# Query and key slabs of the first layer woven into one row of memory and windowed attention pairs, and a new order of weight and mask work on GpSimd in the second layer

## The edit

In the first layer the projection stage keeps 4 slabs (two memory queries, two values). Then one woven row follows: 8 memory pairs, then 24 windowed pairs. Steps 0 to 7 take two query and two key slabs, 12 matmuls a step; steps 8 to 23 take the other four query slabs, 6 matmuls a step, all in one accumulator, since the other accumulator's bank takes transposes; the last eight steps take single input tiles of the output projection. In both layers GpSimd now makes its w_lo split at the head of a step, before the chore, and the chores of the row's first tile wait for the first accumulator only. In the second layer the parts of the output projection in the last eight steps come in another order.

```diff
@@ plan
-    proj(10, 2, 1)
-    out[-1].queries = (0, 1, 2, 4)
+    proj(2, 2, 1)
+    out[-1].queries = (0,)
+    out[-1].woven = True
+    att(nt=2, blocks=m_blocks, bias=None, sink=None, qt=0, kt=0, group=1, y=6, layer=0)
+    out[-1].woven = True
+    slabs(2 * 2, UP)
     att(nt=6, blocks=a_blocks, bias="alibi", sink=0, qt=0, kt=6, group=3, y=0, layer=0)
-    att(nt=2, blocks=m_blocks, bias=None, sink=None, qt=8, kt=0, group=1, y=6, layer=0)
-    tail(2, 1, 0, False, (3, 1))
+    out[-1].woven = True
+    slabs(4, UP)
+    tail(2, 1, 0, False, (3, 1), woven=True)
@@ which slab, and which split, belongs to a step
-        OUT_PARTS = {24: [(0, 6), (0, 7)], 25: [(0, 0), (0, 1)], 26: [(0, 2)], 27: [(1, 6), (1, 7)], 28: [(1, 0)],
-                     29: [(1, 1)], 30: [(1, 2)], 31: [(0, 3)]}
+        OUT_FIRST = {24: [(0, 0)], 25: [(0, 1)], 26: [(0, 2)], 27: [(0, 6)], 28: [(0, 7)], 31: [(0, 3)]}
+        def woven_slab(a, p):
+            first, u, n = a.slab0 // 2, p.at // 4, p.at % 4
+            if u >= W_TILES:
+                return None
+            if u < 2 or not shares_keys(a):
+                return first + u, n // 2, range(n % 2 * DT // 2, (n % 2 + 1) * DT // 2), n // 2
+            return first + 2 + (u - 2) // 2, u % 2, range(n * DT // 4, (n + 1) * DT // 4), 0
+        def shares_keys(a):
+            return stages[stages.index(a) + 1].group > 1
+        def out_pair(a):
+            return a.slab0 // 2 + (4 if shares_keys(a) else W_TILES)
+        def woven_splits(a, p):
+            first, u, n = a.slab0 // 2, p.at // 4, p.at % 4
+            if n < 2:
+                if u == 1 or (u <= W_TILES and u and not shares_keys(a)):
+                    return [(first + u, 1, n)]
+                return [(out_pair(a), 1, n)] if u == W_TILES else []
+            if u >= W_TILES:
+                return []
+            if not shares_keys(a) or u == 0:
+                return [(first + u + 1, 0, n - 2)]
+            return [(first + 2 + (u - 1) // 2, 1 - u % 2, n - 2)]
+        OUT_PARTS = {24: [(0, 0), (0, 1)], 25: [(0, 2)], 26: [(0, 6), (0, 7)], 27: [(1, 0), (1, 1)], 28: [(1, 2)],
+                     29: [(1, 6)], 30: [(1, 7)], 31: [(0, 3)]}
@@ GpSimd, attend_woven
-                for s in range(RING):
-                    pool.wait_ge(acc_free[s], first)
+                pool.wait_ge(acc_free[0], first)
                 for n in (0, 1, 2):
                     chores[a][n](0)
+                pool.wait_ge(acc_free[1], first)
                 stream(a.slab0 + 2)
                 pool.wait_ge(val_kept, a.val0)
                 for p in row:
                     u, n = p.at // 4, p.at % 4
+                    for q, s, part in woven_splits(a, p):
+                        split_lo(q, s, UP, (part,))
                     if p.at + 4 < len(row):
                         then = row[p.at + 4]
                         if then.st is b and n < 2:
-                            pool.wait_ge(acc_free[n], first + then.tile + 1)
+                            if then.tile < 2 or not shares_keys(a):
+                                pool.wait_ge(acc_free[n], first + then.tile + 1)
+                            elif n == 0:
+                                pool.wait_ge(acc_free[then.tile % 2], first + 2 + (then.tile - 2) // 2 + 1)
                         chores[then.st][n](then.tile)
-                    if n < 2 and 1 <= u <= W_TILES:
-                        split_lo(first + u, 1, UP, (n,))
-                    if n >= 2 and u < W_TILES:
-                        split_lo(first + u + 1, 0, UP, (n - 2,))
@@ ScalarE, one step of the row
                         if p.back(1).exists:
                             turned_woven(p.back(1))
                         probs(p, 1)
+                        if p.back(1).exists:
+                            spread(p.back(1))
+                        if p.back(2).exists:
+                            move_y(p.back(2))
                         if p.back(3).exists:
                             y_hi(p.back(3))
                         split_woven(p)
@@ TensorE, transposes of a pair (banks 4 and 2 where there is a sink)
+                    if p.st.sink is not None:
+                        pe.wait_ge(acc_free[1], st.slab0 // 2 + 2)
                     for j, (col, n, _) in enumerate(p.c["chunks"]):
                         for h in range(2):
+                            if p.st.sink is not None:
+                                to = bank(4 - 2 * h)[0:n, j * P:(j + 1) * P]
+                            else:
+                                to = bank(4)[0:n, (2 * h + j) * P:(2 * h + j + 1) * P]
@@ TensorE, the slab part of a step
-                    q, s, half = st.slab0 // 2 + u, n // 2, n % 2
-                    if half:
-                        second_half(q, s)
-                    else:
-                        begin(q, s)
-                    products(q, s, range(half * DT // 2, (half + 1) * DT // 2), h_hi[st.h], h_lo[st.h], 0, DT - 1)
+                    q, s, tiles, at = woven_slab(st, p)
+                    if tiles[0] == 0:
+                        begin(q, s)
+                        if s != at or (shares_keys(st) and p.at >= 8):
+                            pe.wait_ge(acc_free[1 - s], q + s)
+                    if tiles[0] == DT // 2:
+                        second_half(q, s)
+                    products(s, at, tiles, h_hi[st.h], h_lo[st.h], 0, DT - 1)
@@ TensorE, after the last step
-                    out_parts([(1, 3)])
+                    if not shares_keys(st):
+                        out_parts([(1, 3)])
                     values(last.back(1))
                     values(last)
-                    out_parts([(0, 4), (1, 4), (0, 5), (1, 5)])
+                    if shares_keys(st):
+                        out_parts([(0, 4)] + [(1, k) for k in (0, 1, 2, 6, 7, 3)])
+                    else:
+                        out_parts([(0, 4)])
+                    out_parts([(1, 4), (0, 5), (1, 5)])
@@ VectorE, one step of the row
                         scores(p)
+                        if p.back(1).exists:
+                            invert(p.back(1))
                         evict_woven(p)
```

More of the change, by code:

```diff
@@ L672, in _ @@
                     for i in range(st.nt):
-                        stream(st.slab0 + 4 + 2 * i)
+                        if st.group == 1:
+                            stream(st.slab0 + 4 + 2 * i)
+                        elif i % 2 == 0:
+                            stream(st.slab0 + 4 + i)
                         if i + 2 < st.nt:
@@ L760, in stage_k @@
                     elif st.woven:
-                        src, kt = ring_tiles(st, i)[1], t
+                        src, kt = ring_tiles(st, i // st.group)[1], t
                     else:
@@ L837, in attend_woven @@
                     y_lo_of(p.st, p.tile, p.b)
-                streamed(2 * (first + W_TILES) + 2)
+                streamed(2 * out_pair(a) + 2)
             def attend(st, nxt, nv):
@@ L1076, in attend @@
             def attend(st):
-                off = 1 if st.sink is None else 0
                 def probs(p, h):
@@ L1082, in probs @@
                     act.wait_ge(max_ready, 2 * p.count + h + 1)
-                    s_h = s_sb[0:p.nq, p.slot, h, off:p.n + 1]
+                    s_h = s_sb[0:p.nq, p.slot, h, (1 if st.sink is None else 0):p.n + 1]
                     src, sign = s_h, -1.0
@@ L1140, in spread @@
                 def spread(p):
-                    if st.summed:
+                    if p.st.summed:
                         return
+                    if p.row and p.back(2).exists and p.back(2).st.summed:
+                        act.wait_ge(y_ready, p.count - 1)
                     act.wait_ge(inv_ready, p.kept + 1)
@@ L1193, in turned_woven @@
                     act.wait_ge(pt_done, 2 * p.count + 2)
-                    act.wait_ge(pv_done, p.count - 1)
+                    if counted(p.count - 1):
+                        act.wait_ge(pv_done, p.count - 1)
+                    if p.st.sink is not None:
+                        n = len(p.c["chunks"])
+                        for h in range(2):
+                            last = nc.scalar.activation(
+                                p_t[:, p.slot, h, 0:n, :],
+                                bank(4 - 2 * h)[:, 0:n * P].rearrange("p (c n) -> p c n", n=P), ACT.Copy)
+                        last.then_inc(pt_ready[0], 1)
+                        return
                     nc.scalar.activation(p_t[:, p.slot, :, 0:2, :], bank(4).rearrange("p (h c n) -> p h c n", h=2, n=P),
@@ L1198, in split_woven @@
                 def split_woven(p):
[L1199 to L1203, removed]
+                    for q, s, part in woven_splits(st, p):
+                        split_hi(q, s, UP, (part,))
                 if st.woven:
@@ L1215, in attend @@
                     turned_woven(last)
-                    for k in (2, 1, 0):
-                        y_hi(last.back(k))
+                    spread(last)
```

(72 more changed lines are left out.)

## The program it belongs to

```python
def first_block(x, mem, ...):
    mem_n = rmsnorm(mem, norm_mem)
    for i in range(2):
        h = rmsnorm(x, norm_mix[i])
        mkv = mem_n @ w_mem_kv[i]            # keys and values of 4 memory heads, 256 memory tokens
        if i == 0:
            q, k, v, qm = split(h @ w_in_a)  # 12 query heads, 4 key/value heads (groups of 3)
            y_tok = windowed_gqa(q, k, v, sink_a)      # |t-s| <= 128, ALiBi, one sink logit per head
        else:
            q, k, v, qm = split(h @ w_in_b)  # 12 query, 12 key/value heads
            y_tok = neighbourhood_attn(q, k, v, rpb_b) # 2-D window with a relative position bias
        y_mem = memory_attn(qm, mk, mv)      # dense, 4 heads
        x = x + concatenate([y_tok, y_mem]) @ w_out[i]
        x = x + swiglu_ffn(rmsnorm(x, norm_ffn[i]))
    return rmsnorm(x, norm_final)
# then second_block: a delta-rule layer and a sliding-window layer, not touched
```

## Where the time went without the edit

| | |
|---|---|
| time, median of 3 runs | 2651.76 us (2647.85 to 2651.86) |
| profiled execution: time, span | 2646.34 us, 2644.6 us |
| TensorE busy over the span | 2541.5 us (96%), mean granted clock 0.981 |
| first layer: first scores, last projection matmul before them | 121.39 us, 120.17 us |
| first layer: scores of the memory pairs, period | 192.61, 195.00, 197.46, 199.93 us: 2.45 us |
| first layer: first matmul of the output projection | 209.57 us, after 3.19 us idle |
| second layer: first scores, end of the steps | 676.26 us, about 840 us |
| second layer: a memory step with 12 slab matmuls | scores at 700.80, 705.76, 710.71 us: 4.95 us |
| second layer: wait of the first output slab for w_lo | 3.41 us, ending at 802.36 us |

### One profiled run, no edit

The page is one execution under the profiler, slowest core; times in us unless marked ns, Lnnn a source line. Parts: engine busy times, 40 slices in busy tenths (PEclk is TensorE's granted clock), DMA queues, the critical chain, the costliest instruction groups (busy, mean ns, idle before and its releaser), DMA issues.

```text
span 2644.6 us, 46681 instructions
## 1 busy us (share of the span) xinstructions
PE 2541.5 (96%) x16758; PEld 2196.2 (83%) x16758; DVE 959.7 (36%) x1748; ACT 919.9 (35%) x1988; POOL 1201.3 (45%) x1039
## 2 busy tenths in 40 slices
PE   7999999999999999999998979999999888999999
PEld 7767888888776888888997869999999667998897
DVE  4263221223445221226753433422432543441341
ACT  4284322232244322234242223322233565322231
POOL 4554444444565444444442534444444443444443
PEclk9999999999999999999998989999999999999999
DMA  5211232232121222232221002232222100223222
GB/s 174 80 42 64 95 103 87 91 106 83 53 63 58 92 95 99 87 107 88 83 77 41 2 20 93 87 101 78 92 93 75 33 25 33 90 93 99 92 93 97
DMA packets 59473, 209.16 MB, mean 79 GB/s; under 512 B 8544, under 2 KB 11232, under 8 KB 59360
## 3 DMA queue, kind: packets, MB, share of 16 engines
q1 hardware_dynamic: 59360, 207.66, 24.1%
HBM read 205.54 MB, written 2.10 MB: 79 GB/s over the span
## 4 chain that ended last, share of the span: by engine, by line
PE 90%; DVE 4%; ACT 2%; issue 2%; POOL 1%; SPq 1%; DVEq 0%; DMA 0%; ACTq 0%; POOLq 0%
PE ps L1466 74%; PE ps L1694 3%; PE ps L1660 2%; PE ps L1642 1%; PE ps L1830 1%; PE ps L1591 1%; PE ps L1619 1%; PE ps L1819 1%; DVE s_sb L2013 1%; PE ps L1481 1%; PE ps L1669 1%; PE ps L1684 1%; DVE y_sb L1988 0%; DVE s_sb L1988 0%; PE ps L1604 0%
## 5 line engine op out<-in xcount | busy, mean ns | idle before, releaser
L695 POOL TENSOR_TENSOR w_lo<-raw,w_hi 128x512 fp32r<-128x512 f32 (+1 forms) x704 | 977.4, 1409 | 1156.1 <-ACT w_hi L987 1155.7
L987 ACT ACTIVATE w_hi<-raw 128x512 fp32r<-128x512 f32 (+1 forms) x704 | 428.2, 653 | 1276.0 <-PE ps L1466 1256.5
L1466 PE MATMUL ps<-h_hi,w_hi 128*128 128x264 f32 (+2 forms) x2832 | 791.4, 329 | 11.4 <-POOL h_lo L910 8.0
L1466 PE MATMUL ps<-h_lo,w_hi 128*128 128x264 f32 (+2 forms) x2832 | 789.5, 328 | 0.0
L1466 PE MATMUL ps<-h_hi,w_lo 128*128 128x264 f32 (+2 forms) x2832 | 786.8, 328 | 0.0
L1466 PEld LDWEIGHTS ps<-h_hi,w_hi 128*128 128x128 f32 x2832 | 479.8, 189 | 64.9 <-issue 13.8
L1466 PEld LDWEIGHTS ps<-h_lo,w_hi 128*128 128x128 f32 x2832 | 476.5, 189 | 48.1 <-issue 1.0
L1466 PEld LDWEIGHTS ps<-h_hi,w_lo 128*128 128x128 f32 x2832 | 476.7, 189 | 47.2
L1466 PE MATMUL ps<-act_lo,w_hi 128*128 128x512 f32 (+1 forms) x880 | 280.5, 351 | 0.0
L1466 PE MATMUL ps<-act_hi,w_lo 128*128 128x512 f32 (+1 forms) x880 | 279.8, 350 | 0.0
L1466 PE MATMUL ps<-act_hi,w_hi 128*128 128x512 f32 (+1 forms) x880 | 278.8, 349 | 0.0
(11 more groups left out here) (311 smaller groups left out, 2785.0 us busy)
## 6 DMA issues: line engine op xcount, KB each, us to landing
raw<-slabs_d SPq DMA_DIRECT2D x288, 512.0 KB, 3.3
raw<-slabs_d SPq DMA_DIRECT2D x64, 704.0 KB, 4.0
bias_sb<-alibi_d SPq DMA_DIRECT2D x6, 384.0 KB, 3.7
x<-x_d SPq DMA_DIRECT2D x1, 2048.0 KB, 13.5
out_d<-x SPq DMA_DIRECT2D x8, 256.0 KB, 4.4
rpb_raw<-rpb_d SPq DMA_DIRECT2D x6, 256.0 KB, 2.7
mem_in<-mem_d SPq DMA_DIRECT2D x1, 1024.0 KB, 7.2
cst<-consts_d SPq DMA_DIRECT2D x1, 792.0 KB, 9.4
```

The source lines that it names most:

```text
L695: nc.gpsimd.tensor_tensor(w_lo[:, s, a * P:b * P], raw[:, s, a * P:b * P], w_hi[:, s, a * P:b * P].bitcast(f32), ALU.subtract).then_inc(lo ...
L987: nc.scalar.activation(w_hi[:, s, a * P:b * P], raw[:, s, a * P:b * P], ACT.Copy)\
L1466: last = nc.tensor.matmul(ps[:, s * 2 * BANK + po:s * 2 * BANK + po + n], w[:, s, wk], columns(a, k, to, n), start=(k == 0 and w is w_hi a ...
```

## Expected

The prediction took TensorE as nearly the bound in both places. First layer 9 us gained, second layer 5 gained and 20 lost, made 5 us slower: 2656 us, range 2643 to 2667.

## Timing with the edit

Run time stayed within half a per cent, up by 0.43%.

| | before | after |
|---|---|---|
| median | 2648.89 us (10 runs) | 2660.09 us (10 runs, 2657.01 to 2667.57) |
| ratio | | 1.0043, 95% interval 1.0033 to 1.0053 |
| span of the profiled execution | 2644.6 us | 2657.6 us |
| TensorE busy, mean granted clock | 2541.5 us, 0.981 | 2544.9 us, 0.979 |
| first layer: last value slab turned, to the eviction of the third output slab | 75.46 to 227.97: 152.5 us | 77.50 to 226.31: 148.8 us |

The changed kernel is 11.2 us slower. The two traces cut cleanly at four marks. The stretch of the first layer became 3.7 us shorter, that of the second 15.6 us longer. Of the rest of the 13.0 us between the spans, 2.0 us lie ahead of the first layer's row, where the code is the same, and the parts between and behind the two stretches together became 1.0 us shorter.

A forecast was written before the change was run, and what follows sets the result against it.

The forecast's parts named there:

- The late masks: Second layer: mask ends near 764.1 instead of 759.2, TensorE stalls 3.2 us at five tiles, 16 us.
- The clock behind the stops: Second layer: about 2 us of low clock behind each of four new mask stalls.
- the old wait for the output slab's w_lo: Second layer: an existing 3.41 us wait, to be replaced by the last of the five mask stalls.
- The forecast's way to the other side: Mask stalls draw no clock loss, first layer's late splits hide: 15 and 6 gained, 13 lost, 2644 us.
- The start of the second layer's row: Second layer: earlier chores shorten the 3.55 us wait and the half clock behind it, about 5 us gained.
- The gain in the first layer: First layer: a 146 us stretch becomes 128 us of work plus about 8 us, 9 us gained.
- the seams: First layer: start, change to memory pairs, 3.19 us before output projection, each followed by low clock; what it can give back.
- The late splits: First layer: ScalarE splits weights only after moving y, each new slab's w_lo some 1.4 us late, about 8 us.
- the forecast's stretch: First layer: fourth projection slab to the end of the first two output slabs, 146 us before the change.
- The sum: Whole kernel: 9 us and 5 us gained, 20 us lost, so 5 us slower.

## Review

### Why the forecast of a small loss held, and the step that was mis-sized

**The main cause.** The change made the kernel 11.2 us slower because, in the second layer, GpSimd now splits half a weight slab before it makes the bias mask of the next tile. The split has to wait for ScalarE's rounding, and the 3.2 us mask waits behind it. VectorE needs the mask for the tile's first score, and TensorE may not go on before VectorE's maximum. That happened at five tiles and left TensorE idle for 16.1 us; a sixth stop brings it to 16.8. The kernel before with only this order changed took 2668.77 us, 20.6 us more than before; the changed kernel with only this order put back in the second layer took 2639.72 us, 20.4 us less than with it, and its second layer had no wait for the maximum.

**The late masks: predicted, and right in size.** The forecast took from the trace that the mask would end 4.9 us later and that TensorE would stall 3.2 us, five times, 16 us. Measured were one stop of 2.84 us, three of 2.96 and one of 4.34 (at the step with six instead of twelve woven matmuls, where less work covers it), 16.1 us, and a sixth of 0.77. The first of them, on the timeline of the changed kernel:

```profile
712.65 1.29 POOL L734 TENSOR_TENSOR w_lo<-raw,w_hi 128x512 fp32r<-128x512 f32 x1 [2.56 <-ACT w_hi L1027]
713.89 3.17 POOL L829 TENSOR_TENSOR bias_sb<-rpb_raw,cst 128x512 f32<-128x512 f32 x3
717.51 0.52 PE L1645 MATMUL ps<-k_hi,q_hi 64*128 64x256 f32 x2 [2.84 <-DVE n_max L2081]
```

Here GpSimd lies idle 2.56 us for w_hi while the mask, whose inputs are there, stands behind. The Trainium skill (Perfetto Trace Analysis, Tensor Engine Instruction) says that ScalarE, VectorE and GpSimd are strict first-in, first-out; the idle time ahead of a mask that waits for nothing agrees.

**The clock behind the stops: about right.** The forecast added 2 us for each of four new stops. The second layer's stretch grew by 15.6 us. Idle time accounts for 16.8, less the 3.4 us of the old wait for the output slab's w_lo, less 4.0 gained at the row's start: 9.4 us. The 6.2 us that are left are what lower clock may have cost, less what it had cost behind that old wait (0.82 and 0.84 in the ten microseconds from 800, kernel before): in the changed kernel the granted clock was 0.65 to 0.67 in the ten microseconds from 740 and from 815, 0.76 and 0.90 from 715, 0.88 and 0.78 from 765, and with the old order put back it was 1.00 all through the stretch. Not each stop drew it: from 790 to 795 TensorE was busy for 2.04 of 5 us, and the clock stayed at 1.00. The forecast's way to the other side, 2644 us, needed stops that draw no low clock; four of the five drew it. The Trainium skill (TensorE: Matmul & The Clock Gate, What's actually happening) lists two states, 1.2 and 2.4 GHz. By that these shares are mixes of the two.

**The start of the second layer's row: right.** Five microseconds were expected from staging the first tile after one accumulator is free instead of two. From the end of the last value slab to the scores of the third step the kernel took 14.96 us before and 10.95 after, 4.0 us less. The 3.55 us wait for k_lo became one of 1.61 us for the values.

**The gain in the first layer: mis-sized, and this is the step that failed.** Nine microseconds were forecast from filling the seams between projection, windowed pairs, memory pairs and output projection (its own terms, 146 less 128.3 and 8, give 9.7); the stretch became 3.7 us shorter, 148.8 against 152.5 us. The forecast ended its own stretch with the second output slab, and there put 128 us for the work and about 8 for weight splits that come 1.4 us late. The late splits were seen, but over-priced: there were four waits of TensorE of up to 1.1 us, 4.3 in all. What was not seen is a second queue of the same kind. In the last eight steps there are at most three woven matmuls a step, so steps are short, and the key of the last tile was staged behind a late split. TensorE waited 2.9 us for it, and the clock was 0.66 over the five microseconds from 195:

```profile
191.56 1.27 POOL L734 TENSOR_TENSOR w_lo<-raw,w_hi 128x512 fp32r<-128x512 f32 x1 [1.17 <-ACT w_hi L1027]
...
193.46 1.26 POOL L764 TENSOR_TENSOR k_lo<-ring,k_hi 128x512 fp32r<-128x512 f32 x1
...
194.78 0.39 PE L1645 MATMUL ps<-k_hi,q_hi 64*128 64x256 f32 x2 [2.93 <-POOL k_lo L764]
```

With the chores first in both layers this wait was gone and the stretch took 145.3 us; with the weight rounded ahead of moving y as well, the four waits for w_lo were gone and it took 140.2 us, 12.3 us less than before. So the seams held more than nine microseconds, and the queues in front of TensorE kept most of it. Two traces of the same first-layer code, with the new and the old order in the second layer, differ by 1.5 us (148.8 and 147.3), so the 3.5 us for the key's wait are rough. The end of the first two output slabs and the start of the third, kernel after, and the last matmul of the first two with both queues gone:

```profile
218.66 0.39 PE L1754 MATMUL ps<-y_r,w_lo 128*128 128x512 f32 x1
...
220.50 0.73 PE L1520 MATMUL ps<-y_w,w_hi 128*128 128x512 f32 x2 [1.46 <-POOL w_lo L734]
```

```profile
210.07 0.39 PE L1754 MATMUL ps<-y_r,w_lo 128*128 128x512 f32 x1
```

Counted from the end of the turning of the last value slab (78.10, and 78.16 with both queues gone), the forecast's stretch took 140.9 us, 137.4 with the chores first and 132.3 with both queues gone. So the work, with its small waits, came to 132.3 us and not 128, the late splits to 5.1 and not 8, and the key's wait with its clock to 3.5 and not nothing: 140.9 against 136. The third output slab then waited another 1.46 us for its w_lo, which the forecast did not look at.

**The sum.** Forecast were 9 and 5 gained and 20 lost, 5 us slower. Measured by stretches it is 3.7 gained and a second layer 15.6 us longer, against a forecast of 15. The direction was right, the place and the chain were right, and the first layer's gain makes 5.3 of the 6.2 us by which the loss of 11.2 us exceeds the forecast. That the second layer came out so near is in part luck. With the old order put back there, its stretch was 163.7 us, 27.3 less than the 191.0 of the changed kernel; 1.6 of these lie at the row's start, where the clock fell in the changed kernel (0.83 from 675 to 680) and not in the other. That leaves 25.7 us for the late masks with their low clock, against 24 forecast (16 and 8), and 10.1 us gained by the rest of the change, against 8.4 (5 and the old wait of 3.4). Both are 1.7 us larger, and they cancel.

### What to carry to other kernels

In a queue that runs in order, put the work whose inputs are there ahead of work that still waits for another engine, above all where the first feeds the critical engine. The weight split ahead of the mask cost some 20 us here (20.6 in the kernel before, 20.4 in the changed one), with the busy time of GpSimd the same (1201.3 us in the kernel before, 1200.8 with the order changed). Before moving a chore, read two things from the trace: how long the moved item waits for its own inputs (here 2.6 to 3.1 us for w_hi), and which engine wants the item behind it first. And when a change is made for one layer through shared code, look at what it does to the other: here the first layer's stretch became 3.7 us shorter, and the order that came with it hid that.

### What the runs showed of the hardware that was not expected

The late part of the kernel, which no variant touches, took a different time in the one traced execution of each. From the second layer's third output slab to the end these took 1797.3 us (before), 1796.6 (after), 1803.1 (old order in the second layer), 1802.6 (new order in the kernel before), 1807.8 (chores first in both) and 1809.7 us (weight ahead of y as well). The granted clock over some 200 us of the last layer's attention, in the kernel before and in the last of these, each 1193 us behind that slab's eviction:

```profile
2040.00:2240.00 200.00, 174.92 (x1444) 138.81 (x1444) 88.21 (x308) 113.73 (x400) 82.29 (x124) 0.94 0.09 30
```

```profile
2018.00:2218.00 200.00, 177.96 (x1363) 137.21 (x1362) 84.66 (x302) 109.37 (x393) 78.47 (x122) 0.86 0.07 25
```

The clock there was 0.94 and 0.86 with the same instructions, and the 200 us held 1444 matmuls and 1363. The 81 fewer are 5.6%, by estimate 11 us of the 12.4 between the two late parts, as much as the whole effect studied here; that is why the time of each layer was read between marks in the trace. One kernel spreads as widely by itself. The ten executions with the chores first in both layers took from 2633.57 us at a mean clock of 0.981 to 2650.61 us at 0.973, and those of the kernel before 2642.9 us at 0.981 to 2653.1 us at 0.977. So one trace does not show that a variant has a slower late part, and a difference of a few microseconds between two medians of four to ten executions is not safe. What makes the clock fall more often in some executions was not tried, and stays open.
